# A first layer's input projection by seven block products, and six heads' decay weights made in its stage

**Profile.** How to read it: one execution, slowest core, us unless ns; L and a number is a source line. 1 busy time by engine, 2 the same in 40 slices (tenths; PEclk the granted TensorE clock), 3 DMA queues, 4 the chain that set the end, 5 groups by cost and what they waited for, 6 DMA issues and landing times. The chain is left out here.

```text
span 2618.7 us, 87032 instructions
## 1 busy us (share of the span) xinstructions
PE 2274.7 (87%) x37784; PEld 1651.2 (63%) x37785; DVE 1060.2 (40%) x2686; ACT 549.7 (21%) x1197; POOL 290.9 (11%) x487
## 2 busy tenths in 40 slices
PE   8997988888899988877898889978889987887897
PEld 4445546666688755655676645868886465665674
DVE  1306442222553854322333366366765342222333
ACT  2126211111400631100111131034442111110111
POOL 1001223223100010000000010012333100000001
PEclk9998999999999999988999999989999999998998
DMA  9602169999413106999999932010002289999995
GB/s 342 269 33 97 50 237 353 379 388 382 168 46 112 53 19 235 416 429 429 427 398 428 409 116 72 33 58 3 4 5 84 100 357 429 428 428 429 427 407 231
DMA packets 92275, 635.63 MB, mean 243 GB/s; under 512 B 22741, under 2 KB 43481, under 8 KB 58090
## 3 DMA queue, kind: packets, MB, share of 16 engines
q1 hardware_dynamic: 48272, 584.61, 54.2%
q0 software_dynamic: 12752, 29.14, 3.5%
q10 hardware_dynamic: 31114, 19.86, 2.4%
HBM read 588.42 MB, written 45.12 MB: 242 GB/s over the span
## 5 line engine op out<-in xcount | busy, mean ns | idle before, releaser
L1323 PE MATMUL ps<-ring,arena 128*32 128x128 f32 x13056 | 403.4, 282 | 96.0 <-DMA ring<-in_experts 62.4
L1323 PEld LDWEIGHTS ps<-ring,arena 128*32 128x32 f32 x13056 | 374.2, 114 | 138.9 <-DMA ring<-in_experts 72.4
L1534 DVE TENSOR_TENSOR arena<-arena,ps 128x64 f32<-128x64 f32 x292 | 64.6, 221 | 565.9 <-ACT arena L1382 565.9
L1382 ACT ACTIVATE arena<-ps 128x64 f32<-128x64 f32 x292 | 65.5, 224 | 1055.0 <-PE ps L1323 929.8
L1334 PE MATMUL ps<-ring,arena 128*32 128x256 f32 x3264 | 207.8, 387 | 34.3 <-DVE arena L1537 19.5
L1300 PE MATMUL ps<-x_tok,arena 128*32 128x256 f32 x3456 | 217.8, 390 | 19.0 <-issue 10.8
L1323 PE MATMUL ps<-arena 128*32 128x128 f32 x5632 | 176.1, 284 | 43.6 <-DMA arena<-in_experts 32.2
L1323 PEld LDWEIGHTS ps<-arena 128*32 128x32 f32 x5632 | 162.4, 114 | 62.4 <-DMA arena<-in_experts 37.3
L1334 PEld LDWEIGHTS ps<-ring,arena 128*32 128x32 f32 x3264 | 108.8, 111 | 112.0 <-issue 29.6
L1273 PE MATMUL ps<-ring,arena 128*128 128x512 f32 x384 | 170.5, 600 | 3.4 <-PEq L2861 1.7
L1300 PEld LDWEIGHTS ps<-x_tok,arena 128*32 128x32 f32 x3456 | 119.8, 114 | 78.9 <-issue 30.1
(11 more groups left out here) (506 smaller groups left out, 3233.8 us busy)
## 6 DMA issues: line engine op xcount, KB each, us to landing
ring<-in_experts SPq DMA_DIRECT2D x165, 2048.0 KB, 24.7
arena<-in_experts SPq DMA_DIRECT2D x50, 2048.0 KB, 24.9
xt_mem<-in_experts SPq DMA_DIRECT2D x25, 2048.0 KB
ring<-in_mixer_chunks SPq DMA_DIRECT2D x24, 2048.0 KB, 12.4
xybuf<-arena ACTq DMA_DIRECT2D x602, 32.0 KB, 7.0
xybuf<-arena SPq DMA_DIRECT2D x1, 9216.0 KB, 51.2
xbuf<-arena SPq DMA_DIRECT2D x1, 9216.0 KB, 32.5
arena<-xbuf POOLq DMA_DIRECT2D x168, 32.0 KB, 6.3
```

What stands on the lines that cost most here:

```text
L1323: ins = pe.matmul(ps[at, 2 + half, 0:P], xg[:, k, :], w_gu[half][:, k, q, :], start=(k == 0), stop=(k == NK - 1))
L1382: act.activation(silu_g[:, half, :], ps[:, 2 + half, 0:HALF], ACT.Silu).then_inc(s_silu[half], 1)
L1534: dve.tensor_tensor(hidden[:, half, :], silu_g[:, half, :], ps[:, 2 + half, HALF:P], ALU.mult)\
```

**Starting point.**

| | before |
|---|---|
| median of three runs | 2622.52 us (2621.42 to 2628.83) |
| the profiled execution's own time | 2620.4 us |
| its span | 2618.7 us |
| TensorE busy | 2274.7 us (87%) |
| VectorE busy | 1060.2 us (40%) |
| ScalarE busy | 549.7 us (21%) |
| mean granted TensorE clock | 0.960 |

**Reference program.**

```python
IN_SIZES = (SSD_INNER, SSD_CONV_DIM, SSD_HEADS, ATT_INNER, ATT_INNER, ATT_INNER, ATT_HEADS)

def _hybrid_mixer(h, w_in, b_in, conv_w, conv_b, a_log, d_skip, ssd_norm_g, w_out):
    bsz, s, _ = h.shape
    proj = jnp.einsum('bsd,de->bse', h, w_in) + b_in
    z, xbc, dt_raw, q, k, v, f_raw = _split_cols(proj, IN_SIZES)
    xbc = jax.nn.silu(_causal_dwconv(xbc, conv_w, conv_b))
    xs, bm, cm = _split_cols(xbc, (SSD_INNER, SSD_GROUPS * SSD_STATE, SSD_GROUPS * SSD_STATE))
    xs = xs.reshape(bsz, s, SSD_HEADS, SSD_HEAD_DIM)
    bm = bm.reshape(bsz, s, SSD_GROUPS, SSD_STATE)
    cm = cm.reshape(bsz, s, SSD_GROUPS, SSD_STATE)
    dt = jax.nn.softplus(dt_raw.astype(jnp.float32))
    a = -jnp.exp(a_log.astype(jnp.float32))
    y = _ssd_scan(xs, dt, a, bm, cm, d_skip).reshape(bsz, s, SSD_INNER)
    y = (y * jax.nn.silu(z.astype(jnp.float32))).reshape(bsz, s, SSD_GROUPS, SSD_INNER // SSD_GROUPS)
    y = y * lax.rsqrt(jnp.mean(jnp.square(y), axis=-1, keepdims=True) + RMS_EPS)
    y_ssd = (y.reshape(bsz, s, SSD_INNER) * ssd_norm_g).astype(h.dtype)
    q = q.reshape(bsz, s, ATT_HEADS, ATT_HEAD_DIM)
    k = k.reshape(bsz, s, ATT_HEADS, ATT_HEAD_DIM)
    v = v.reshape(bsz, s, ATT_HEADS, ATT_HEAD_DIM)
    log_f = jax.nn.log_sigmoid(f_raw.astype(jnp.float32))
    y_att = _forgetting_attention(q, k, v, log_f).reshape(bsz, s, ATT_INNER)
    merged = jnp.concatenate([y_ssd, y_att.astype(h.dtype)], axis=-1)
    return jnp.einsum('bse,ed->bsd', merged, w_out)
```

**Change tried.** Each chunk's product is cut into 2 x 2 blocks on each side and computed by seven block products (Winograd's form of Strassen's algorithm) instead of eight. VectorE forms four sums of weight blocks per chunk (one of them in place) and, once, four sums of token blocks; ScalarE copies the first product, VectorE joins the other products with it into the result, and ScalarE then adds the bias in place. V's bias row goes into three of the products. The token sums lie in the memory of `x_tok`, which is loaded again in the next stage, and weight sums of q, k and v lie in ring slots, so that one chunk of the output projection is loaded later. The diagonal blocks of six heads' weights are clamped by VectorE and their exponentials taken by ScalarE in this stage.

```diff
-        EARLY_HEADS = 3
-        head_weights = [view(slot(4 + h // 3), h % 3 * TRI, TRI) for h in range(6)] + [view(xt_mem, 2 * TRI, TRI), view(rows, 0, TRI)]
+        EARLY_HEADS = 6
+        head_weights = [view(slot((4, 1)[h // 3]), h % 3 * TRI, TRI) for h in range(6)] + [view(xt_mem, 2 * TRI, TRI), view(rows, 0, TRI)]
...
+        def token_blocks(m):
+
+            return {"A11": m[:, 0:4, 0:HT], "A21": m[:, 0:4, HT:T], "A12": m[:, 4:8, 0:HT], "A22": m[:, 4:8, HT:T]}
+
+        def weight_blocks(w):
+
+            return {"B11": w[:, 0:4, 0:HT], "B12": w[:, 0:4, HT:T], "B21": w[:, 4:8, 0:HT], "B22": w[:, 4:8, HT:T]}
+
+        def with_token_sums(m, mem):
+            return {**token_blocks(m), **{f"S{n + 1}": mem[:, n * 4 * HT:(n + 1) * 4 * HT].rearrange("p (k t) -> p k t", k=4) for n in range(4)}}
+
+        def with_weight_sums(w, mem, at=(0, 4 * HT, 8 * HT)):
+            new = [mem[:, n:n + 4 * HT].rearrange("p (k t) -> p k t", k=4) for n in at]
+            return {**weight_blocks(w), "T1": weight_blocks(w)["B12"], "T2": new[0], "T3": new[1], "T4": new[2]}
+
+        FACTORS = {1: ("A11", "B11"), 2: ("A12", "B21"), 3: ("S4", "B22"), 4: ("A22", "T4"), 5: ("S1", "T1"), 6: ("S2", "T2"), 7: ("S3", "T3")}
+        UNIT_ORDER = (1, 2, 6, 7, 5, 4, 3)
+        EMPTIED = {1: "P1", 2: "C11", 6: "U2", 7: "U3", 5: "U4", 4: "C21", 3: "C12"}
+        JOINS = ("C11", "U2", "U3", "C22", "U4", "C21", "C12")
+
+        def product_half(pe, p, x, w, bank, by_token, half, row=None):
+
+            xa, wb = x[FACTORS[p][0]], w[FACTORS[p][1]]
+            at = slice(half * P, (half + 1) * P)
+            to = ps[:, bank, half * HT:(half + 1) * HT]
+            if row is not None:
+                pe.matmul(to, ones[0:1, :], row, start=True, stop=False)
+            for k in range(4):
+                lhs, rhs = (xa[:, k, at], wb[:, k, :]) if by_token else (wb[:, k, at], xa[:, k, :])
+                ins = pe.matmul(to, lhs, rhs, start=(k == 0 and row is None), stop=(k == 3))
+            return ins
+
+        def product(pe, p, x, w, bank, by_token, row=None):
+            product_half(pe, p, x, w, bank, by_token, 0, row)
+            return product_half(pe, p, x, w, bank, by_token, 1, row)
+
+        def bank_halves(bank):
+            return ps[:, bank, :].rearrange("p (n t) -> p n t", n=2)
+
+        def result_blocks(d, by_token):
+
+            lo, hi = d[:, 0:2, :], d[:, 2:4, :]
+            near, far = slice(0, HT), slice(HT, T)
+            if by_token:
+                return {"C11": lo[:, :, near], "C12": lo[:, :, far], "C21": hi[:, :, near], "C22": hi[:, :, far]}
+            return {"C11": lo[:, :, near], "C12": hi[:, :, near], "C21": lo[:, :, far], "C22": hi[:, :, far]}
+
+        def token_sum(dve, n, x):
+            return dve.tensor_tensor(*{1: (x["S1"], x["A21"], x["A22"], ALU.add), 2: (x["S2"], x["S1"], x["A11"], ALU.subtract),
+                                       3: (x["S3"], x["A11"], x["A21"], ALU.subtract), 4: (x["S4"], x["A12"], x["S2"], ALU.subtract)}[n])
+
+        def weight_sum(dve, n, w):
+            return dve.tensor_tensor(*{3: (w["T3"], w["B22"], w["B12"], ALU.subtract), 1: (w["T1"], w["B12"], w["B11"], ALU.subtract),
+                                       2: (w["T2"], w["B22"], w["T1"], ALU.subtract), 4: (w["T4"], w["T2"], w["B21"], ALU.subtract)}[n])
...
-            chunk_of = {"z": 0, "xs": 1, "bc": 2, "q": 3, "k": 4, "v": 5}
-            jobs = [("gate", 0)] + [("z", j) for j in range(4)] + [("gate_turned", 0)]
-            jobs += [(n, j) for n in ("xs", "bc", "q", "k") for j in range(4)]
-            jobs += [("xs_turned", j) for j in range(NT)] + [("v", j) for j in range(4)] + [("cb", n) for n in range(8)]
-            at = {job: n for n, job in enumerate(jobs)}
-            c0, m0, e0, z0 = consts.take(3), mm.take(len(jobs)), ev.take(len(jobs)), dve_a.take(32)
+            names = ["z", "xs", "bc", "q", "k", "v"]
+            UNITS, Z, XS, BC, Q, K, V = 6, *range(6)
+            jobs = [("gate", 0)] + [(p, Z) for p in UNIT_ORDER] + [("gate_turned", 0)]
+            jobs += [(p, u) for u in (XS, BC, Q, K) for p in UNIT_ORDER] + [("xs_turned", j) for j in range(NT)]
+            jobs += [(p, V) for p in UNIT_ORDER] + [("cb", n) for n in range(8)]
+            act_jobs = [("gate", 0), ("copy", Z), ("gate_turned", 0)] + [("z", j) for j in range(4)]
+            for n in ("xs", "bc", "q"):
+                act_jobs += [("copy", names.index(n))] + [(n, j) for j in range(4)]
+            act_jobs += [("copy", K)] + [("k", j) for j in range(4)] + [("xs_turned", j) for j in range(NT)]
+            act_jobs += [("copy", V)] + [("cb", n) for n in range(8)]
+            join_order = [(n, u) for u in range(UNITS) for n in JOINS]
...
+            sums_mem = [(arena, apart), (arena, (5152, 6176, 7200)), (arena, apart)] + [(slot((first + n) % SLOTS), (0, 1024, 2048)) for n in (0, 1, 0)]
+            w = [with_weight_sums(slot((first + u) % SLOTS).rearrange("p (k n) -> p k n", k=NK), *sums_mem[u]) for u in range(UNITS)]
+            dst = [zT, xbc[:, 0:4, 3:515], xbc[:, 4:8, 3:515], qT, kT, v_tok]
+            to = [result_blocks(dst[u], u == V) for u in range(UNITS)]
...
+            for c, last_use in enumerate((V, K, BC, Q, K, V)):
+                used[first + c] = made(3, last_use)
...
-                    stream_mixer(sp, first + SLOTS, first + 8)
...
+                    stream_mixer(sp, first + SLOTS, first + SLOTS + 1)
...
-                            pe.wait_ge(ev.sem, e0 + n - 7)
-                        bank = ps[:, n % 8, :]
+                            pe.wait_ge(*emptied(*jobs[n - 8]))
+                        bank = ps[:, bank_of[name, j], :]
...
-                            c = chunk_of[name]
-                            if j == 0:
-                                wait_chunk(pe, first + c)
-                            w = slot((first + c) % SLOTS).rearrange("p (k n) -> p k n", k=NK)
-                            if name == "v":
-                                pe.matmul(bank, ones[0:1, :], brow, start=True, stop=False)
-                            for k in range(NK):
-                                if name == "v":
-                                    ins = pe.matmul(bank, xT[:, k, j * P:(j + 1) * P], w[:, k, :],
-                                                    start=False, stop=(k == NK - 1))
-                                else:
-                                    ins = pe.matmul(bank, w[:, k, j * P:(j + 1) * P], xT[:, k, :],
-                                                    start=(k == 0), stop=(k == NK - 1))
+                            p, u = name, j
+                            if p == 1:
+                                wait_chunk(pe, first + u)
+                            if p in (6, 4):
+                                pe.wait_ge(*weights_ready({6: 2, 4: 4}[p], u))
+                            if p in (6, 7, 3):
+                                pe.wait_ge(*tokens_ready({6: 2, 7: 3, 3: 4}[p]))
+                            row = {2: brow[:, 0:HT], 5: brow[:, HT:T], 4: minus_brow[:, 0:HT]}.get(p) if u == V else None
+                            ins = product(pe, p, x, w[u], bank_of[name, j], u == V, row)
...
+                        if name == "copy":
+                            act.wait_ge(*made(1, j))
+                            if j == V:
+                                act.wait_ge(zeroed.sem, 32)
+                            ins = act.activation(to[j]["C22"], bank_halves(bank_of[1, j]), ACT.Copy)
...
-                            dst = {"xs": xbc[:, j, 3:515], "bc": xbc[:, 4 + j, 3:515], "q": qT[:, j, :], "k": kT[:, j, :]}[name]
-                            ins = act.activation(dst, bank, ACT.Identity, bias=bcol[:, 4 * (c - 1) + j:4 * (c - 1) + j + 1])
+                            u = names.index(name)
+                            rows_j = dst[u][:, j, :]
+                            act.wait_ge(*joined(JOINS[-1], u))
+                            if name == "z":
+                                ins = act.activation(rows_j, rows_j, ACT.Silu, bias=zcol[:, j:j + 1])
+                            else:
+                                at = 4 * (u - 1) + j
+                                ins = act.activation(rows_j, rows_j, ACT.Identity, bias=bcol[:, at:at + 1])
...
-                        if (name, j) == ("v", 1):
+                        if (name, j) == ("copy", V):
...
+                    def weight_sums(u):
+                        wait_chunk(dve, first + u)
+                        if u >= BC:
+                            dve.wait_ge(*made(4, {BC: Z, Q: Z, K: XS, V: Q}[u]))
+                        if u in (Q, K):
+                            dve.wait_ge(*made(3, u - 3))
+                        weight_sum(dve, 3, w[u]).then_inc(weights_summed.sem, 1)
+                        weight_sum(dve, 1, w[u]).then_inc(weights_summed.sem, 1)
+                        dve.wait_ge(*weights_ready(1, u))
```

(168 more changed lines are left out.)

**Forecast.** TensorE's gapless work was taken to set the projection stage's length. Five plain chunks (16.7 us), V (4.9) and the last pair of heads (3.2) summed to 24.8 us, taken as 24: 2598.5 us, range 2590 to 2612.

**Outcome.** The kernel now needs 0.77% less time.

| | before | after |
|---|---|---|
| median of three runs | 2622.52 us | 2601.79 us (2601.16 to 2606.96) |
| ratio to before, 95% interval | | 0.9923 [0.9905, 0.9941] |
| span of the profiled execution | 2618.7 us | 2599.5 us |
| mean granted TensorE clock | 0.960 | 0.959 |

In a second comparison, beside the experiments, the changed kernel took 2600.01 us against 2622.73: ratio 0.9900 [0.9880, 0.9921]. By these two intervals the gain lies between 15.5 and 31.5 us. The change also moved ScalarE's four squares in the second stage behind its last head, which the diff above left out.

What follows compares the result with a forecast made beforehand.

Steps and rivals of the forecast that it cites:

- The plain chunks: Projection stage: each of five chunks falls from 27.5 to 24.2 us with seven block products, losing 3.3 us, 16.7 together.
- VectorE, which got the sums and joins: Projection stage: VectorE's work comes to about 95 us of 165, sums made a chunk ahead, so TensorE should not wait.
- The way to a slower kernel that was named: Projection stage: VectorE holds PSUM banks or sums come late, TensorE waits 6 us in six chunks, near 2635; slower 0.05.
- The V chunk: Projection stage: V falls from 32.4 to 27.5 us with seven products and six half-width bias rows, losing 4.9 us.
- V's half-width bias row: V chunk: each of six half-width bias rows takes about 0.55 us, estimated from 1.12 us of a full one.
- the last pair of heads: Next stage: VectorE limits, eight products and two outputs of about 1.43 us end near 215.7, 3.2 us earlier.

**Why the prediction was right in the whole and off in four terms.**

The time was forecast at 2598.5 us and came out at 2601.79, inside the range of 2590 to 2612. The main cause of the gain is the one forecast: TensorE does seven block products of 3.45 us per chunk where it did the work of eight, in the projection stage, which it fills without a gap. The projection fell from 172.48 to 152.66 us with TensorE busy in all of it. With the eighth product made again and everything else of the change kept, it took 173.38 us, and the output projection began at 292.61 us instead of 272.87, near the 294.74 of the kernel before. With eight products and only the six early heads the kernel took 2616.87 us; with seven products and three early heads 2603.40, against 2622.73 before.

- The plain chunks: 27.5 us each was to become 24.2, and q's took 24.17; 3.3 us saved, five times, at the forecast size.
- VectorE, which got the sums and joins, was said to have room beside TensorE, with about 95 us of work in a stage of 165. It had 84.63 in 152.66, and TensorE never waited for a sum or a bank. The way to a slower kernel that was named, 6 us of waits per chunk, did not occur at all.
- The V chunk was to lose 4.9 us and lost 3.3. The step that failed is V's half-width bias row, estimated at 0.55 us from half of the 1.12 us that a full one's record lasts. By the chunks' lengths six of them cost 29.11 - 24.17 = 4.94 us, 0.82 each, and a full one before cost (32.37 - 27.49) / 4 = 1.22. Two records of 256 columns take 0.43 us of the one and two of 512 take 0.86 of the other, so 0.39 and 0.36 are left: the part that does not depend on columns. The rows of the weight loads in the changed kernel show where it lies. Where 128-row products follow one another the load starts 0.21 us ahead of its product (156.11 against 156.32), but at each change between 128 and 1 rows it starts together with it (151.32 and 151.94 for both), after 0.33 us idle:

```profile
151.32 0.29 PEld L482 LDWEIGHTS ps<-rows,cst 1*128 1x128 f32 x2 [0.33 <-issue]
151.94 1.59 PEld L485 LDWEIGHTS ps<-ring,xt_mem 128*128 128x128 f32 x8 [0.33 <-issue]
153.87 0.29 PEld L482 LDWEIGHTS ps<-rows,cst 1*128 1x128 f32 x2 [0.33 <-issue]
...
156.11 6.88 PEld L485 LDWEIGHTS ps<-ring,x_tok 128*128 128x128 f32 x32
```

  The Trainium skill's page "TensorE: Matmul & The Clock Gate", section "Step-by-step: what each phase is for", says that a weight load is pulled ahead of running products when the row groups don't conflict or it goes to the background weight buffer. The trace agrees for the 128-row products, which start every 0.216 us with no gap, and shows that at a change of the row count it did not happen. That the late load is the whole of the 0.39 us is read from these starts; no run tests it alone.
- In the next stage the last pair of heads was to start 3.2 us earlier beyond the shift, with VectorE as the limit: eight head products and two outputs, ten steps of 1.43 us each, 14.3 together. VectorE was the limit, but the sum left out that its first output waits for TensorE's first pair, 1.35 us. From VectorE's first head product to the pair it took 198.41 - 182.85 = 15.6 us instead of the forecast 14.3, and the gain was 23.48 - 21.53 = 1.95 us.
- Not in the sum: the products of that pair took 2.32 us instead of 4.47, 2.15 less, because they ran at the full 2.4 GHz (granted 1.00) after a wait of 1.80 us. Before, they ran at 1.2 GHz (0.50) after one of 4.08.
- Also not in the sum: the projection began 1.26 us later (24.22 against 22.96). It does not go with the seven products, but it does go with the early heads: z began at 22.96 and 22.99 in the two traces with three of them and between 23.91 and 24.22 in the four with six. The delay is there before the projection's first product, when the transposes of the input end, which the change does not touch; its cause stays open. Their row in the kernel before:

```profile
9.55 5.13 PE L201 MATMUL ps<-cst,x_tok 128*128 128x128 f32 x32 [9.55 <-PEq L345]
```

  And in the changed kernel:

```profile
9.54 6.40 PE L201 MATMUL ps<-cst,x_tok 128*128 128x128 f32 x32 [9.54 <-PEq L345]
```

  Between the pair and the output projection 0.8 us were lost (72.16 us against 71.35, at a granted clock of 0.93 against 0.95).

The account up to the output projection: 19.82 + 1.95 + 2.15 - 1.26 - 0.81 = 21.85 us, which is 294.74 - 272.89. The medians give 20.7 and, in the second comparison, 22.7. The difference is smaller than the scatter of the stages behind, where two executions of the changed kernel that begin the output projection within 0.02 us of each other end 5.4 us apart. That the forecast came so near is in part luck: V and the start of the pair fell 2.9 us short of it, the clock gave 2.15 back that nobody had counted, and the later start and the stretch behind the pair took 2.1.

**What to carry to other kernels.**

In a stage that one engine fills without a gap, at a steady clock, that engine's work is the sum to make. Here nearly an eighth of it went to an engine that had room and the stage became 19.8 us shorter; with the eighth product put back, 19.7 of the 21.9 us gained at the output projection were gone again. Scaling a small piece by its columns is the weak step: read its fixed part from the starts of its neighbours (here 0.82 us for a bias row, where half its record gave 0.55), not from its length. When the whole run scatters by several us, judge a local change by a landmark right behind it.

**What was not expected.**

The clock of the last pair of heads changed together with the wait before it. After a wait of 4.08 us the pair ran at a granted clock of 0.50, which is 1.2 GHz, and took 4.47 us. After 3.28 us (seven products, three early heads) it began at 2.4 GHz, fell to 1.2 some 1.3 us later and took 3.23. After 1.80 us it ran at 2.4 GHz and took 2.32, in the changed kernel and with six early heads alone. So half of the 4.3 us that the early heads are worth by themselves is clock, and shortening the wait by 2 us gave twice that. The length of the wait alone does not settle it: one of 4.43 to 4.45 us stands before the first heads' products in all six traces, and these took from 5.89 to 7.35 us.

Cutting the products from 512 to 256 columns cost almost nothing: records of 256 columns start 0.2158 us apart ((121.85 - 97.68) / 112), and those of 512 in the kernel before 0.4292 (109.97 us for 256 of them, one of which comes 0.10 late), half of which is 0.2146. The Trainium skill's page "TensorE: Matmul & The Clock Gate", section "Wait — 56ns, not 53.3ns?", gives a fixed cost of about 2.5 ns per product at the full clock, whatever its width; the traces agree, with 2.4 ns per record by twice the difference of 1.2 ns.
